# A ring shared by weight slabs and cache pages: V and convolution products moved in between the pieces of attention

**Profile.** One profiled execution on the slowest core, in us unless ns is written; L12 is line 12 of the kernel. 1 busy time (PEld: TensorE's weight loads), 2 busy tenths in 40 slices (PEclk: granted clock), 3 DMA queues, 4 the chain that ended last, 5 costly groups with the idle time before them and its releaser, 6 DMA issues.

```text
span 2819.3 us, 51013 instructions
## 1 busy us (share of the span) xinstructions
PE 2653.1 (94%) x20082; PEld 2553.1 (91%) x20082; DVE 1560.0 (55%) x1983; ACT 928.8 (33%) x923; POOL 358.8 (13%) x675
## 2 busy tenths in 40 slices
PE   7999999999999999977667699999999999999997
PEld 7999999999999999964434499999999999999997
DVE  5555555555555633457877655555555555555665
ACT  5222322222222423424444343232222232222443
POOL 2000000000000200046665311000000000000233
PEclk9999999999999999988888799999999999999999
DMA  6444444444444344458999944444444444444342
GB/s 232 151 150 151 149 148 149 149 149 149 149 149 149 136 149 172 163 194 301 372 372 386 343 177 152 153 151 148 149 150 149 151 149 147 148 151 148 136 150 82
DMA packets 87889, 500.51 MB, mean 178 GB/s; under 512 B 9937, under 2 KB 9938, under 8 KB 44178
## 3 DMA queue, kind: packets, MB, share of 16 engines
q1 hardware_dynamic: 86834, 493.97, 48.4%
q0 software_dynamic: 992, 5.69, 0.6%
HBM read 493.01 MB, written 6.61 MB: 177 GB/s over the span
## 4 chain that ended last, share of the span: by engine, by line
PE 84%; DMA 5%; SPq 4%; ACT 2%; issue 2%; DVE 2%; POOL 1%; POOLq 0%; DVEq 0%; ACTq 0%
PE bank L1283 27%; PE bank L1284 27%; PE bank L1285 27%; DMA raw<-k_pool 3%; SPq L349 2%; DMA raw<-v_pool 2%; SPq L351 2%; PE bank L1385 1%; POOL ssq L437 1%; PE bank L1458 1%; ACT x_hi L594 1%; ACT w_hi L576 1%; PE bank L1439 0%; DVE w_lo L850 0%; DVE proj L1273 0%
## 5 line engine op out<-in xcount | busy, mean ns | idle before, releaser
L1283 PE MATMUL bank<-x_hi,w_hi 128*128 128x320 f32 x3968 | 1230.0, 310 | 19.1 <-DVE w_lo L859 12.4
L1284 PE MATMUL bank<-x_lo,w_hi 128*128 128x320 f32 x3968 | 1228.0, 309 | 0.0
L1285 PE MATMUL bank<-x_hi,w_lo 128*128 128x320 f32 x3968 | 1227.9, 309 | 0.0
L850 DVE TENSOR_TENSOR w_lo<-raw,w_hi 128x2048 fp32r<-128x2048 f32 x336 | 769.6, 2290 | 360.1 <-ACT w_hi L576 344.8
L576 ACT CAST w_hi<-raw 128x2048 fp32r<-128x2048 f32 x321 | 611.0, 1903 | 903.8 <-PE bank L1285 903.7
L1283 PEld LDWEIGHTS bank<-x_hi,w_hi 128*128 128x128 f32 x3968 | 746.7, 188 | 21.5 <-issue 13.7
L1284 PEld LDWEIGHTS bank<-x_lo,w_hi 128*128 128x128 f32 x3968 | 746.8, 188 | 0.2
L1285 PEld LDWEIGHTS bank<-x_hi,w_lo 128*128 128x128 f32 x3968 | 746.6, 188 | 0.0
L1283 PE MATMUL bank<-mid_hi,w_hi 128*128 128x320 f32 x1408 | 435.3, 309 | 1.0 <-DVE w_lo L850 1.0
L1285 PE MATMUL bank<-mid_hi,w_lo 128*128 128x320 f32 x1408 | 435.1, 309 | 0.0
L1284 PE MATMUL bank<-mid_lo,w_hi 128*128 128x320 f32 x1408 | 435.1, 309 | 0.0
(11 more groups left out here) (199 smaller groups left out, 1526.4 us busy)
## 6 DMA issues: line engine op xcount, KB each, us to landing
raw<-slabs_ffn SPq DMA_DIRECT2D x264, 1024.0 KB, 4.8
raw<-k_pool SPq DMA_DIRECT2D x128, 512.0 KB, 5.5
raw<-v_pool SPq DMA_DIRECT2D x128, 512.0 KB, 5.8
raw<-slabs_in SPq DMA_DIRECT2D x40, 1024.0 KB, 4.8
raw<-slabs_ple SPq DMA_DIRECT2D x18, 1024.0 KB, 4.8
raw<-slabs_out SPq DMA_DIRECT2D x16, 1024.0 KB, 4.8
h<-x_t SPq DMA_DIRECT2D x4, 640.0 KB, 8.3
y_t<-proj SPq DMA_DIRECT2D x4, 640.0 KB, 3.6
```

Of the source, the lines that this page charges most:

```text
L850: vt.tensor_tensor(w_lo[n % 2][:, :, :], raw[n % 4][:, :].rearrange("p (k n) -> p k n", n=P), w_hi[n % 2][:, :, :].bitcast(F32), ALU.subtr ...
L1283: mm(out, w_hi[w2][:, t, :], xh, start=start, stop=False)
L1284: mm(out, w_hi[w2][:, t, :], xl, start=False, stop=False)
L1285: return mm(out, w_lo[w2][:, t, :], xh, start=False, stop=stop)
```

**Timings so far.**

- median of 3 runs: 2822.46 us (2821.25 to 2823.07)
- span of the profiled execution: 2819.3 us
- PE busy: 2653.1 us (94%)
- DVE busy: 1560.0 us (55%)
- ACT busy: 928.8 us (33%)
- POOL busy: 358.8 us (13%)
- DMA: 500.51 MB, mean 178 GB/s

**Task.**

```python
h = h + 0.5 * swiglu(rms_norm(h, W['g_ffn1']), ...)              # 2048 -> 5632 -> 2048
u = rms_norm(h, W['g_mix']) @ W['w_in']                          # 2048 -> 5120: q, k, v (1024 each), conv input (2 x 1024)
lam = exp(sum(lambda_q1 * lambda_k1)) - exp(sum(lambda_q2 * lambda_k2)) + lam_init
o_attn = attend(q, k, v, lam)       # softmax of map 0 minus lam times softmax of map 1, with an ALiBi bias, 8 heads;
                                    # sample tokens attend to the cached pages and to the new tokens
o_attn = (rms_norm(o_attn, W['g_subln']) * (1.0 - lam_init)).reshape(b, s, ATTN_WIDTH)
o_conv, conv_new = conformer_conv(c_in, conv_prev, ...)          # a * sigmoid(g), 31 taps, group norm, silu
h = h + jnp.concatenate([o_attn, o_conv], axis=-1) @ W['w_out']
h = h + 0.5 * swiglu(rms_norm(h, W['g_ffn2']), ...)
gate = jax.nn.sigmoid(rms_norm(h, W['g_ple']) @ W['w_ple_gate'])
h = h + (p_l @ W['w_ple_proj']) * gate                           # then a last rms_norm; h, k, v and the conv state go out
```

**Change tried.** The ring of buffers grows from four to five, the fifth in half of what was `w_lo`. After the 16 slabs of Q and K, one static order of ring entries holds K pages, the other 24 w_in slabs, and V pages. With the keys of the first sequence two V slabs are multiplied in each quarter of the sequence; after that, each quarter scores 4 pages of sequence `it`, turns and weighs 4 pages of sequence `it - 1`, and in two of three quarters multiplies one convolution slab. Slabs are split in halves into three buffers. x_hi and x_lo must now live through attention, so S lies where h lay: GpSimd stores h (2.6 MB) to DRAM after the norm, and it is loaded back ahead of the w_out results. The loops over sequences are unrolled, ET holds a quarter instead of a whole sequence, the maximum of the scores is taken while they are read, and the square roots of this stage become Ln and Exp. Prompt heads and convolution groups follow a period of three quarters. The inputs of w_out are split during the last quarters.

The diff, cut to its core:

```diff
+N_PRE = 16
+N_WIN = N_IN - N_PRE
+RING = 5
+WBUF = 3
+GROUPS = PAGES // 4
+PERIOD = 3
...
+def slabs_at(it, q):
+    if it == 0:
+        return (2 * q, 2 * q + 1)
+    c, r = divmod(4 * (it - 1) + q, PERIOD)
+    return (8 + 2 * c + r,) if c < 8 and r < 2 else ()
+def slabs_before(it):
+    return sum(len(slabs_at(i, q)) for i in range(it) for q in range(GROUPS))
+def ring_order():
+    order = []
+    for it in range(NB + 1):
+        for q in range(GROUPS):
+            if it < NB:
+                order += [("K", KV_SLOTS * it + 2 * q + e) for e in range(2)]
+            order += [("S", k) for k in slabs_at(it, q)]
+            if it:
+                if it == NB and q == GROUPS - 1:
+                    order.append(("O", 0))
+                order += [("V", KV_SLOTS * (it - 1) + 2 * q + e) for e in range(2)]
+    return order
+ORDER = ring_order()
...
+        h_keep = nc.dram_tensor("h_keep", (P, KD, NTOK), F32, kind="Internal").ap()
...
+        S = place("S", [P, 2, KCOLS], offset=h_at)
...
+        ring = raw + [place("raw4", [P, SLAB * P], offset=w_at + 3 * 4 * SLAB * P)]
+        wh_at = [w_at + 4 * SLAB * P * i for i in (0, 2, 1)]
+        wh_hi = [place(f"wh_hi{i}", [P, 8, P], F32R, offset=o) for i, o in enumerate(wh_at)]
+        wh_lo = [place(f"wh_lo{i}", [P, 8, P], F32R, offset=o + 4 * 8 * P) for i, o in enumerate(wh_at)]
...
-            load_keys(0, lambda g: sp.wait_ge(w_lo_done, S_OUT - KV_SLOTS + 1 + g))
-            load_keys(1, lambda g: keys_used(0, g))
-            load_values(0, lambda g: keys_used(1, g))
...
+            def slot_free(n, e):
+                if n < RAW:
+                    sp.wait_ge(w_lo_done, S_OUT - RAW + n + 1)
+                elif n < RING:
+                    sp.wait_ge(slab_done, S_OUT)
+                else:
+                    kind, at = ORDER[n - RING]
+                    if kind == "K":
+                        sp.wait_ge(k_used, at + 1)
+                    elif kind == "V":
+                        sp.wait_ge(v_used, at + 1)
                     else:
+                        sp.wait_ge(wl_done, 2 * at + e + 1)
+            for n, (kind, at) in enumerate(ORDER):
+                slot = n % RING
+                if kind == "S":
+                    for e in range(2):
+                        slot_free(n, e)
+                        sp.dma_start(ring[slot][:, 1024 * e:1024 * e + 1024],
+                                     slabs_in[N_PRE + at, :, 1024 * e:1024 * e + 1024]
+                                     ).then_inc(ring_in[slot][e], 16)
+                    continue
+                slot_free(n, 1)
+                if kind == "O":
+                    slab(slabs_out, 0, S_OUT, slot, None)
+                else:
+                    two_pages(k_pool if kind == "K" else v_pool, at // KV_SLOTS, at % KV_SLOTS, slot)
+            held = {n % RING: at for n, (kind, at) in enumerate(ORDER) if kind == "V"}
+            sp.wait_ge(v_used, held[OUT_SLOT[1]] + 1)
+            slab(slabs_out, 1, S_OUT + 1, OUT_SLOT[1], None)
+            sp.wait_ge(turned, 10 * NB)
+            for t in range(4):
+                sp.dma_start(h[:, 4 * t:4 * t + 4, :], h_keep[:, 4 * t:4 * t + 4, :]).then_inc(h_back[t], 16)
+            for j in range(2, RAW):
+                sp.wait_ge(v_used, held[OUT_SLOT[j]] + 1)
+                slab(slabs_out, j, S_OUT + j, OUT_SLOT[j], None)
...
+            pool.wait_ge(x_done, X_IN + KD)
+            pool.wait_ge(sq_done, 2 * KD)
+            pool.dma_start(h_keep, h[:, :, :]).then_inc(h_kept, 16)
...
+            def half_up(n):
+                slot, full = ring_full(("S", n // 2))
+                e = n % 2
+                act.wait_ge(ring_in[slot][e], full)
+                if n < WBUF:
+                    act.wait_ge(slab_done, S_OUT - 1 if n < 2 else S_OUT)
+                else:
+                    act.wait_ge(half_mm, n - WBUF + 1)
+                nc.scalar.copy(wh_hi[n % WBUF][:, :, :],
+                               ring[slot][:, 1024 * e:1024 * e + 1024].rearrange("p (k n) -> p k n", n=P)
+                               ).then_inc(wh_done, 1)
+            def slab_up(k):
+                half_up(2 * k)
+                half_up(2 * k + 1)
...
+            def exp_scores(b, groups):
+                act.wait_ge(maxed, b + 1)
+                if b >= 2:
+                    act.wait_ge(l_done, b - 1)
+                for g in groups:
+                    cols = slice(512 * g, 512 * g + 512) if g < 4 else slice(PAST, KCOLS)
+                    for half in range(2):
+                        nc.scalar.activation(S[:, half, cols], S[:, half, cols], ACT.Exp,
+                                             bias=e_bias[b % 2][:, half, g:g + 1],
+                                             accum_out=l_part[b % 2][:, half, g:g + 1]).then_inc(exped, 1)
...
+            def conv_root(c):
+                act.wait_ge(var_mm, c + 1)
+                if c:
+                    act.wait_ge(ln_z, c)
+                nc.scalar.activation(rms[:, :], G_BANK[:, 0:NTOK], ACT.Ln, bias=eps[:, 1:2],
+                                     scale=1.0 / P).then_inc(ln_log, 1)
+                act.wait_ge(ln_log, c + 1)
+                nc.scalar.activation(rms[:, :], rms[:, :], ACT.Exp, scale=-0.5).then_inc(ln_r, 1)
...
+            slab_up(0)
+            for q in range(GROUPS):
+                slab_up(2 * q + 1)
+                if q:
+                    v_copy(2 * q - 1)
+                slab_up(2 * q + 2)
+                v_copy(2 * q)
+            v_copy(7)
+            exp_scores(0, (0, 1))
+            for it in range(1, NB + 1):
+                b = it - 1
+                for q in range(GROUPS):
+                    c, r = position(it, q)
+                    if q == 0 and b:
+                        out_read(b - 1)
+                    if r == 2:
+                        if 0 <= c - 2 < 8:
+                            conv_sigmoid(c - 2)
+                        if c < 8:
+                            glu_sigmoid(c)
+                        exp_tables()
+                    copy_ET(b, q)
+                    if q == 0:
+                        exp_scores(b, (2, 3, 4))
+                    if r == 0 and c < 8:
+                        slab_up(8 + 2 * c + 1)
+                        head_exps(c)
+                    if r == 1 and c < 8:
+                        head_copy(c)
+                    if r == 2:
+                        if c < 8:
+                            head_root(c)
+                        if 0 <= c - 1 < 8:
+                            conv_square(c - 1)
+                        if c + 1 < 8:
+                            slab_up(8 + 2 * (c + 1))
+                        if 0 <= c - 1 < 8:
+                            conv_root(c - 1)
+                    if q == 1:
+                        copy_ET(b, "new")
+                    if r == 1 and c < 8:
+                        head_out(c)
...
+            def half_low(n):
+                slot, _ = ring_full(("S", n // 2))
+                e = n % 2
+                dve.wait_ge(wh_done, n + 1)
+                vt.tensor_tensor(wh_lo[n % WBUF][:, :, :],
+                                 ring[slot][:, 1024 * e:1024 * e + 1024].rearrange("p (k n) -> p k n", n=P),
+                                 wh_hi[n % WBUF][:, :, :].bitcast(F32), ALU.subtract).then_inc(wl_done, 1)
+            def slab_low(k):
+                half_low(2 * k)
+                half_low(2 * k + 1)
+            def read_scores(b, q):
+                dve.wait_ge(k_used, KV_SLOTS * b + 2 * q + 2)
+                if b:
+                    dve.wait_ge(turned, 10 * (b - 1) + TURN_AT[q] + 2)
+                for half in range(2):
+                    vt.tensor_tensor_reduce(out=S[:, half, 512 * q:512 * q + 512], in0=K_BANK[half][:, :],
+                                            in1=bias_tab[:, half, :], scale=1.0, scalar=-3.0e38, op0=ALU.add,
+                                            op1=ALU.max, accum_out=g_max[:, half, q:q + 1]).then_inc(s_read, 1)
...
+            slab_low(0)
+            tables()
+            dve.wait_ge(h_kept, 16)
+            for q in range(GROUPS):
+                read_scores(0, q)
+                slab_low(2 * q + 1)
+                read_v(2 * q)
+                slab_low(2 * q + 2)
+                read_v(2 * q + 1)
+            read_new(0)
+            maxima(0)
+            dve.wait_ge(state_in, 16)
+            dve.wait_ge(small_in, 16 * N_SMALL)
+            dve.wait_ge(consts, 2)
+            for it in range(1, NB + 1):
+                b = it - 1
+                for q in range(GROUPS):
+                    c, r = position(it, q)
+                    if it < NB:
+                        read_scores(it, q)
+                    if q == 0 and b:
+                        out_store(b - 1)
+                    if q == 1:
+                        inverse_sums(b)
+                    if r == 0:
+                        if 0 <= c - 2 < 8:
+                            conv_scale(c - 2)
```

(248 more changed lines are left out.)

971 lines of the change are left out of this document (462 added, 509 removed).

**Estimate beforehand.** The prediction bounded the merged slab and attention stage by DMA (438 us) and TensorE (443 us). Adding 45 us for waits gave about 487 us instead of 563, 76 us less, so 2746 us, range 2705 to 2800.

**Effect.** New time over old: 0.9965, so close to no change.

The changed kernel takes 2813.13 us (median of 7 runs, 2811.18 to 2817.36) against 2822.46 us before: the ratio is 0.9965, with a 95% interval from 0.9954 to 0.9976. It is faster, but by 9 us where 76 us were forecast, and the time lies above the range. The profiled execution spans 2812.2 us.

A forecast was written before the change was run, and what follows sets the result against it.

The forecast's parts named there:

- What bounds the two stages, and what they leave: Last 24 w_in slabs and attention: TensorE limits one, DMA the other; 563 us together, overlaid under two nearly equal bounds.
- 438 us (DMA): Merged stage: 256 pages of 512 KB and 24 slabs of 1024 KB, 159 MB, moved at 364 GB/s.
- 443 us (TensorE): Merged stage: 167 us of V and convolution slabs plus 276 us of attention work on TensorE.
- the 396 us of attention: Attention and what leads to w_out in the kernel before, taken as running from 1238 to 1634 us.
- a share of 0.7: Attention in the kernel before: TensorE taken as busy 0.7 of 396 us, which gives 276 us.
- A tenth, 45 us, for waits: Merged stage: added for waits between quarters, filling and draining, giving about 487 us instead of 563.
- DMA's volume: Rival in the experiments: the merged stage is bound by the 159 MB DMA moves, with no slack; no chance given.
- The lower clock: Slabs between short attention pieces: half of 24 at 1.2 instead of 2.4 GHz cost 84 us, giving 2830 us; no own chance.
- The direction: Whole kernel: faster with chance 0.89, same 0.02, slower 0.09; 76 us less forecast.

**Why the prediction was right about the bounds and wrong about the time.**

**What bounds the two stages, and what they leave: right in kind, both figures high.** The prediction took the 24 V and convolution slabs to be bound by TensorE and attention by DMA, and put the merged stage between 438 us (DMA) and 443 us (TensorE). In the changed kernel TensorE is busy 419 us from the last K slab to the first w_out products; in the kernel before it was busy 429 us with the same work (1068.1 to 1624.9 us). The 443 us came out high because the 396 us of attention behind them run up to the second w_out slab at 1633.96 (TensorE began the first at 1624.90), and because a share of 0.7 from the middle of attention was taken for all of it. The 438 us took 364 GB/s for the most that DMA moves; the changed kernel moved 396 GB/s in the last 58.5 us before w_out, and at that rate the 159 MB would take about 400 us, an estimate. The bytes also left out h, which is stored and loaded back, 2.6 MB each way.

**A tenth, 45 us, for waits: wrong, and this is the step that failed.** To the larger bound the prediction added a tenth for waits between quarters, filling and draining. In that stretch, 548 us long, TensorE stood idle for 129 us (548.1 less 419.4). The V slabs went as planned, 69 us with TensorE busy 68; the loss lies in the six sequences with convolution slabs, 420 us with TensorE busy 310. The sum treated the engines as streams that overlap where no bound is reached; it named the in-order queues, but followed no operation through them, and the wait allowance was a guess from no row.

**The main cause.** The changed kernel gains 9 us instead of 76 because the convolution slabs are not hidden: with 15 of the 16 left out it takes 2688.0 us, 125 us less, more than the 109 us that they need undisturbed (15 x 7.27). They are not hidden because of order. A slab's load stands in the ring behind two entries of K pages that start only after a score; its halves then take 8 us to land; and ScalarE and VectorE, which must split a slab before TensorE can multiply it, come to that split before they come to the prompt head's exponentials and weights and the reads of scores, which TensorE needs before it may go on to that slab. From 1134 to 1540 us TensorE waited 38.7 us for the head's weights and 25.8 us for score banks. In one such wait VectorE idled 7.08 us in front of a split, and scores that TensorE had finished at 1191.00 were read only at 1202.48, behind that split and ten taps. The Trainium skill, "TensorE: Matmul & The Clock Gate", section "Architectural detail: the array is 16× 32×32, not 1× 128×128", says that ScalarE and VectorE keep strictly to the order of their queues; the trace agrees, with these 11.5 us between the scores' end and their read.

With only the slabs put ahead of the K pages in the ring the kernel took 2778.3 us; with, besides, the second slab of each group of three quarters put ahead of the head's transposes in TensorE's queue, 2746.3 us. Order alone was thus worth 67 us: 35 us by the ring and 32 us by TensorE's queue on top of it. With both, the stretch up to w_out takes 482 us; with as many products TensorE is idle 73 us instead of 129 and busy 409 us instead of 419. That this lands on the forecast to within 1 us is luck: about 443 us of work and 45 us of waits were forecast, and the two errors nearly cancel. What holds the 73 us that are left is only in part known: waits for K pages are the largest single wait, 23.2 us.

**DMA's volume: not the main cause.** With half of each page left out DMA moved 170 instead of 280 GB/s in the stretch, and the kernel still took 2795.0 us, 18 us less than the changed kernel; with the slabs ahead in the ring as well, half pages were worth 12 us.

**The lower clock, named as the strongest way to the other side: real, but small.** The prediction priced half of the 24 slabs at 1.2 GHz, 84 us. Three slabs of the changed kernel in windows (us, PE busy, PEclk, DMA share, GB/s):

```profile
1183.37:1190.64 7.27, 7.27 (x52) 1.00 1.03 409
1314.49:1323.41 8.92, 8.92 (x54) 0.80 0.27 108
1262.11:1271.55 9.44, 9.44 (x54) 0.75 0.84 335
```

The last two are second slabs of a group, which TensorE began after idling 6.3 and 4.0 us for the head's weights: its first products came at half of the speed (0.27 us apart instead of 0.15), then it was granted 2.4 GHz again. That is 1.7 to 2.2 us a slab; for the eight second slabs, if all are like these two, about 15 us, an estimate. The lower clock came with the waits: with the two reorders the mean granted clock of the stretch rose from 0.88 to 0.92, and TensorE's busy time fell by 11 us while its idle time fell by 55 us.

**The direction: right.** Faster, by 0.35%, an eighth of the gain that was forecast. The kernel with 15 convolution slabs left out, and the 109 us that they need undisturbed, make 2797 us: by this estimate the rest of the change (V slabs beside the first keys, loads that start early) gained about 25 us, and the convolution slabs took 16 of them back.

**What to carry to other kernels.**

When two stages with opposite limits are merged, adding their busy times gives only a floor; follow one period in each engine's queue and ask, for every operation that waits for a load, what stands behind it that another engine needs. Put loads of large operands ahead of the short ones that depend on the loop, and let the long, ready product stand in front of the short one that must wait. A row that names "issue" over several us may hide a wait: look in the timeline at what ended just before.

**What was not expected of the hardware.**

A load of 512 KB took 8.1 us to land as half of a slab between pages, where a whole slab of 1024 KB took 4.8 us in the dense stages of the kernel before. Yet this latency is not what the better order changed. With both reorders the median of the 48 halves was still 7.8 us, but ScalarE idled for slabs only 24.1 us instead of 95.2 (1134 to 1540 us): what counted was when the load was issued, so a buffer ring needs its order checked as much as its depth. With half of each page left out the halves landed faster, in 6.7 us, and ScalarE still idled 73.7 us. So halving the page volume helped less (18 us) than moving each convolution slab by two places in the ring (35 us).
